# A hybrid encoder layer on eight cores: the preceding sequence half computed token-major, its chunk columns turned by transposing DMAs

**Trace summary.** One profiled execution on the slowest core, in us unless ns is written; L12 is line 12 of the kernel. 1 busy time (PEld: TensorE's weight loads), 2 busy tenths in 40 slices (PEclk: granted clock), 3 DMA queues, 4 the chain that ended last, 5 costly groups with the idle time before them and its releaser, 6 DMA issues.

```text
span 2080.0 us, 33500 instructions; the slowest of 8 cores (2058.3 to 2080.0 us)
## 1 busy us (share of the span) xinstructions
PE 1920.7 (92%) x10788; PEld 920.6 (44%) x10788; DVE 1129.2 (54%) x2064; ACT 643.5 (31%) x1111; POOL 250.2 (12%) x403
## 2 busy tenths in 40 slices
PE   2597585989999999999999999999999999999998
PEld 1264242434444444444444444444444444444443
DVE  7886777354464627481647355643657173825422
ACT  6583230411323132421432143323241234113211
POOL 6671010100111000100100011000100011000000
PEclk9799798989999999999999999999999999999999
DMA  8979788698679777536653567445654565364333
GB/s 229 207 187 225 201 163 192 122 200 221 226 216 216 201 226 242 162 119 206 203 203 126 178 223 203 146 159 203 202 172 141 191 225 176 110 204 160 139 127 130
DMA packets 123223, 383.89 MB, mean 185 GB/s; under 512 B 42672, under 2 KB 67632, under 8 KB 91696
## 3 DMA queue, kind: packets, MB, share of 16 engines
q1 hardware_dynamic: 107216, 333.77, 48.5%
q0 software_dynamic: 6480, 43.26, 13.4%
q10 hardware_dynamic: 9360, 4.72, 0.9%
HBM read 359.43 MB, written 62.13 MB: 203 GB/s over the span
## 4 chain that ended last, share of the span: by engine, by line
PE 81%; DMA 10%; DVE 3%; issue 2%; ACT 2%; POOL 0%; SPq 0%; DVEq 0%; ACTq 0%; POOLq 0%
PE ps L1024 27%; PE ps L1011 15%; PE ps L1194 14%; PE ps L1154 5%; PE ps L1128 5%; DMA xt_d<-arena 4%; PE ps L940 3%; PE ps L948 3%; PE ps L1135 2%; DMA arena<-w_f 2%; DMA arena<-norm_g 2%; PE ps L1001 1%; DMA arena<-x_prev 1%; DMA w_d<-arena 1%; PE ps L1182 1%
## 5 line engine op out<-in xcount | busy, mean ns | idle before, releaser
L1024 PE MATMUL ps<-arena 128*128 128x512 bf16 (+2 forms) x2848 | 623.5, 379 | 6.3 <-DMA arena<-w_f 3.5
L1024 PEld LDWEIGHTS ps<-arena 128*128 128x128 bf16 x2848 | 275.4, 98 | 329.9 <-issue 14.7
L1011 PE MATMUL ps<-arena 128*128 128x512 bf16 x1536 | 342.8, 382 | 5.7 <-DVE arena L1712 5.3
L1194 PE MATMUL ps<-arena 128*128 128x512 bf16 x1320 | 286.2, 379 | 0.0
L1214 ACT ACTIVATE arena<-arena 128x1024 bf16<-128x1024 f32 (+1 forms) x164 | 169.6, 1034 | 213.8 <-DVE arena L1849 132.9
L1011 PEld LDWEIGHTS ps<-arena 128*128 128x128 bf16 x1536 | 149.2, 98 | 185.0 <-issue 15.2
L1448 ACT ACTIVATE arena<-ps 128x512 f32<-128x512 f32 x176 | 104.2, 597 | 405.1 <-PE ps L1024 372.2
L798 POOL TENSOR_TENSOR arena<-arena 128x1 f32<-128x1 f32 x160 | 52.6, 329 | 1398.0 <-ACT arena L1214 1206.6
L1912 DVE TENSOR_TENSOR arena<-arena,ps 128x512 bf16<-128x512 f32 x176 | 119.6, 686 | 166.8 <-PE ps L1024 152.2
L1194 PEld LDWEIGHTS ps<-arena 128*128 128x128 bf16 x1320 | 128.7, 98 | 154.1
L1921 DVE TENSOR_TENSOR arena<-arena,ps 128x512 f32<-128x512 f32 x64 | 40.0, 683 | 265.0 <-PE ps L1194 260.5
(11 more groups left out here) (149 smaller groups left out, 1972.1 us busy)
## 6 DMA issues: line engine op xcount, KB each, us to landing
arena<-w_d SPq DMA_DIRECT2D x184, 1024.0 KB, 6.3
arena<-w_f POOLq DMA_DIRECT2D x33, 1024.0 KB, 13.1
w_d<-arena SPq DMA_DIRECT2D x24, 1024.0 KB, 11.8
arena<-w_d SPq DMA_DIRECT2D x34, 512.0 KB, 4.9
arena<-x_prev SPq DMA_DIRECT2D x32, 512.0 KB, 11.5
arena<-x_own SPq DMA_DIRECT2D x32, 512.0 KB, 6.6
out<-arena SPq DMA_DIRECT2D x32, 512.0 KB, 2.9
arena<-w_d SPq DMA_DIRECT2D x14, 768.0 KB, 6.0
```

The lines of the kernel that those rows point to most:

```text
L1011: t = pe.matmul(bank(key), w[:, k, i * 128:(i + 1) * 128], hTa[:, k, :], start=(k == 0), stop=(k == 7))
L1024: t = pe.matmul(bank(key)[:, t0:t1], w[:, k, ff * 128:(ff + 1) * 128], hTb[:, k, t0:t1], start=(k == 0), stop=(k == 7))
L1194: t = pe.matmul(bank(("d", tt, h, b)), act[:, f, b * 128:(b + 1) * 128], w[:, fi, :], start=(f == 0), stop=(f == NF - 1))
```

**Starting point.**

- time, median of 3: 2085.33 us (2082.07 to 2093.11)
- span of the profiled execution, slowest core: 2080.0 us (cores 2058.3 to 2080.0 us)
- TensorE busy: 1920.7 us, 92%
- VectorE / ScalarE / GpSimd busy: 1129.2 / 643.5 / 250.2 us
- TensorE busy, 0 to 250 us: 149.64 us
- TensorE busy, 250 to 450 us: 156.45 us
- TensorE busy, 450 to 600 us: 150.00 us
- TensorE by 40 slices (tenths): 2597585989999999999999999999999999999998
- granted clock by 40 slices: 9799798989999999999999999999999999999999
- DMA busy by 40 slices: 8979788698679777536653567445654565364333

**Reference program.**

```python
h    = rms_norm(x, norm1_g)
proj = h @ w_in                       # 1024 -> [u_A 1024 | v_A 1024 | x_B 512 | gate_A 1024 | gate_B 1024]
y_a  = gmlp_mixer(u_a, v_a, ...)      # spatial gating in 128-frame blocks
y_b  = s5_mixer(x_b, ...)             # 32 groups: 16 channels -> 64 complex states, scan over time, GELU, GLU
x    = x + (sigmoid(g_a) * (y_a @ w_branch_a) + sigmoid(g_b) * (y_b @ w_branch_b)) @ w_out
h2   = rms_norm(x, norm2_g)
x    = x + (silu(h2 @ w_ffn_gate) * (h2 @ w_ffn_up)) @ w_ffn_down
out  = rms_norm(x, norm_f_g)
```

**Change tried.** The preceding stage is written anew; the own tiles keep their code apart from the order in which tile 0 begins.

- Blocks of 128 preceding tokens. TensorE turns the raw f32 rows (`prev_columns`), ScalarE evicts them to bf16, and the turned block is now the stationary operand, so tokens come out on the partitions (`prev_input`). The norm's gain is folded into the x_B weights and its per-token factor into the eviction (`input_out`). No scaled rows are made.
- Chunks have 16 steps instead of 8. A quarter of the columns of 1024 tokens is turned on chip by one `dma_start_transpose`, 16 of them in all; the xt_d round trips of the preceding stage are gone. Two accumulating matmuls per group (R3b and R3) give the state columns, 64 per group of 1024 tokens.
- VectorE sums 16 units instead of 32; products with sine and cosine are kept apart and joined once after the swap matmul (`start_state`).
- Powers up to 15 steps are made by VectorE (MR twice as large), the output powers Om and the powers Pc and Ps by GpSimd.
- Weight casts of v and f start after the last table has left the ring; the v blocks of tile 1 run right after tile 0's first part, ahead of its GLU, and tile 0's y round trip is issued by ScalarE.

```diff
+NBLK = 32
+NSTEP = 16
+NUNIT = 16
+        def prev_columns(n):
+            free(("T", n, 0))
+            free(("T", n, 1))
+            pe.wait_ge(L_x[n // 4 % 2][n % 4], 16 * (n // 8 + 1))
+            for k in range(8):
+                t = pe.transpose(out=bank(("T", n, k // 4))[:, k % 4 * 128:(k % 4 + 1) * 128],
+                                 in_=xb2[:, n // 4 % 2, n % 4, k * 128:(k + 1) * 128], identity=ident_f)
+            t.then_inc(E_T, 1)
+        def prev_input(n):
+            free(("X", n))
+            pe.wait_ge(A_T, n + 1)
...
+            for k in range(8):
+                t = pe.matmul(bank(("X", n)), hT_ring[:, n % 4, k, :], wBg[:, k, :], start=(k == 0), stop=(k == 7))
+            t.then_inc(E_X, 1)
+        def prev_states(u):
...
+            for gi in range(8):
+                g = 8 * q + gi
+                o = bank(("S", u))[:, gi * 64:(gi + 1) * 64]
+                pe.matmul(o, R3b[:, g, :], U_prev[:, g, 0:64], start=True, stop=False)
+                t = pe.matmul(o, R3[:, g, 0:128], U_prev[:, g, 64:128], start=False, stop=True)
+            t.then_inc(E_R, 1)
+        def prev_chunks(i):
+            sync.wait_ge(A_X, 8 * i + 8)
+            for q in range(4):
+                if i:
+                    sync.wait_ge(E_R, 4 * (i - 1) + q + 1)
+                sync.dma_start_transpose(out=U_prev[:, 8 * q:8 * q + 8, :],
+                                         in_=X_prev[i % 2][:, 8 * q:8 * q + 8, :, :].rearrange("p g s h -> p (g s h)")
+                                         ).then_inc(L_up[q], 16)
...
-            if i == 6:
-
-                g.wait_ge(E_kt, 8)
-                g.wait_ge(A_O, 1)
-                cast(0, ("wB",), ("v", 0), ("v", 1))
-
         for b in range(4):
             norm(n_norm1(0, b))
-        g.wait_ge(E_x, 4 * NTILES)
-        cast(0, ("f", 0), ("f", 2))
+        g.wait_ge(V_pc, 1)
+        stretch_powers()
+        g.memset(mark, 0.0).then_inc(P_pc, 1)
+        g.wait_ge(E_kt, 8)
+        g.wait_ge(A_O, 1)
+        cast(0, ("v", 0), ("v", 1), ("f", 0))
+        g.wait_ge(S_k, 32)
+        cast(0, ("f", 1))
         for b in range(4):
             v_rstd(0, b)
-        cast(0, ("f", 3), ("f", 4), ("f", 5))
+        cast(0, ("f", 2), ("f", 3), ("f", 4), ("f", 5))
...
+FIRST_ORDER = (("v", 0), ("v", 1), ("sw", 0), ("v", 2), ("R", 0), ("f", 0), ("v", 3), ("R", 1), ("f", 1), ("R", 2), ("f", 2),
+               ("R", 3), ("f", 3), ("Y", 0), ("f", 4), ("Y", 1), ("sp", 0), ("f", 5), ("Y", 2), ("sp", 1), ("Y", 3),
+               ("sp", 2), ("sp", 3))
+        for b in range(4):
+            v_block(1, b)
         glu(0)
```

More of the change, by code:

```diff
@@ L412, in build_program, with count_v, count_extra @@
[L412 to L417, removed]
+    def count_v(tt, b):
+        for h in range(2):
+            count_bank(("v", tt, b, h), A_v, 8 * tt + 2 * b + h + 1)
+    def count_extra(what, u):
+        if what == "S":
+            count_bank(("S", u), V_s, s_prev(u, 2))
+        elif what == "MR":
+            for i in range(8):
+                if u == 0:
+                    count_bank(("MR", i), A_Rd, i + 1)
+                else:
+                    count_bank(("MR", 8 + i), A_R, 9 + i)
+        elif what == "bias":
@@ L418, in build_program @@
             for h in range(2):
                 count_bank(("bias", h), V_bias, 4 * h + 4)
-    for u in range(8):
-        count_bank(("KT", u), A_kt, u + 1)
-    count_load(("wB", 0), E_x, 4 * NTILES + 4)
+        elif what == "KT":
+            count_bank(("KT", u), A_kt, u + 1)
+        elif what == "xB":
+            count_bank(("x", 0, u), A_xt, u + 1)
+    for k in range(NSTEP + 4):
+        if k < NSTEP:
+            for n in (2 * k, 2 * k + 1):
+                for h in range(2):
+                    count_bank(("T", n, h), A_T, n + 1)
+        elif k in (NSTEP + 2, NSTEP + 3):
+            for b in (2 * (k - NSTEP - 2), 2 * (k - NSTEP - 2) + 1):
+                count_bank(("n", n_norm1(0, b)), A_ev, n_norm1(0, b) + 1)
+        for what, u in STEP.get(k, ()):
+            count_extra(what, u)
+        if 1 <= k <= NSTEP:
+            for n in (2 * k - 2, 2 * k - 1):
+                count_bank(("X", n), A_X, n + 1)
@@ L434, in build_program @@
             count_bank(("Y", 0, k), A_y, k + 1)
+        elif what == "v":
+            count_v(0, k)
+        elif what == "sw":
+            for j in range(2):
+                count_bank(("sw", j), V_s, s_start(2))
         else:
             count_sp(0, k)
+    for b in range(4):
+        count_v(1, b)
     count_glu(0)
@@ L535, in slot @@
     def slot(key):
-        return ring[:, load_no[key] % NRING, :]
+        return ring[:, (load_no[key] + NRING - 1) % NRING, :]
     def w_at(key, b=512):
@@ L590, in store @@
                            in_=xb2[:, tt % 2, b, :]).then_inc(S_o[b], 16)
-        for b in range(4):
-            load_prev(0, b)
+        sync.dma_start(out=ident_f, in_=c_ident_f[:, :]).then_inc(L_idf, 16)
+        for n in range(4):
+            load_prev(n)
+        sync.dma_start(out=kbc, in_=k_bc[:, :, :]).then_inc(L_bc, 16)
+        for n in range(4, 8):
+            load_prev(n)
         sync.dma_start(out=ident_bf, in_=c_ident_bf[:, :]).then_inc(L_id, 16)
[L595 to L598, removed]
         sync.dma_start(out=wstage, in_=k_ws[:, :, :]).then_inc(L_ws, 16)
@@ L822, in cast @@
                 g.dma_start(out=slot(key)[:, 0:size], in_=w_f[s, :, 0:size]).then_inc(landed[key][0], 16)
[L824 to L849 removed]
+        n_gen = 0
@@ new lines, in count, with prev_rstd, rsqrt2 @@
+        def count(t):
+            nonlocal n_gen
+            n_gen += 1
+            t.then_inc(P_gen, 1)
+        def prev_rstd(k):
+            ns = slice(2 * k % 8, 2 * k % 8 + 2)
+            g.wait_ge(A_psq, 2 * k + 2)
+            if k >= 4:
+                g.wait_ge(A_X, 2 * k - 6)
+            rsqrt2(rs_p[:, ns], ms_p[:, ns]).then_inc(P_pn, 2)
+        def rsqrt2(out, ms):
+            nonlocal n_rs
+            n_rs += 1
+            g.tensor_tensor(out=out, in0=ms, in1=epsc.to_broadcast([128, 2]), op=ALU.add).then_inc(P_rs, 1)
+            g.wait_ge(P_rs, n_rs)
+            return g.tensor_tensor(out=out, in0=out, in1=nhalf.to_broadcast([128, 2]), op=ALU.pow)
@@ new lines, in output_powers @@
+        def output_powers(hf, ks):
+            gs = slice(16 * hf, 16 * hf + 16)
+            for k in ks:
+                j = (k - 1) % 4
+                count(g.tensor_tensor(out=tmo[:, :, 16 * j:16 * j + 16], in0=Z2[:, gs],
+                                      in1=Pi_[:, 15 - k, gs].unsqueeze(2).to_broadcast([128, 16, 16]), op=ALU.mult))
+                count(g.tensor_tensor(out=Om[:, gs, 16 * k:16 * k + 16], in0=Z1[:, gs],
+                                      in1=Pr[:, 15 - k, gs].unsqueeze(2).to_broadcast([128, 16, 16]), op=ALU.mult))
+                if j == 3:
+                    o = Om[:, gs, 16 * k - 48:16 * k + 16]
+                    g.wait_ge(P_gen, n_gen)
+                    count(g.tensor_tensor(out=o, in0=o, in1=tmo, op=ALU.add))
+                    g.wait_ge(P_gen, n_gen)
@@ new lines, in stretch_powers @@
+        def stretch_powers():
+            k = 1
+            while k < 15:
+                w = min(k, 15 - k)
+                yr, yi = (p[:, :, k:k + 1].to_broadcast([128, 32, w]) for p in (Pc, Ps))
+                xr, xi = (p[:, :, 1:1 + w] for p in (Pc, Ps))
+                m1, m2 = (c[:, 0:32 * w].rearrange("p (g k) -> p g k", k=w) for c in (a1, a2))
+                count(g.tensor_tensor(out=m1, in0=xr, in1=yr, op=ALU.mult))
+                count(g.tensor_tensor(out=m2, in0=xi, in1=yi, op=ALU.mult))
+                g.wait_ge(P_gen, n_gen)
+                count(g.tensor_tensor(out=Pc[:, :, k + 1:k + 1 + w], in0=m1, in1=m2, op=ALU.subtract))
+                g.wait_ge(P_gen, n_gen)
+                count(g.tensor_tensor(out=m1, in0=xr, in1=yi, op=ALU.mult))
+                count(g.tensor_tensor(out=m2, in0=xi, in1=yr, op=ALU.mult))
+                g.wait_ge(P_gen, n_gen)
+                count(g.tensor_tensor(out=Ps[:, :, k + 1:k + 1 + w], in0=m1, in1=m2, op=ALU.add))
+                g.wait_ge(P_gen, n_gen)
+                k += w
@@ new lines, in pool_program @@
+        g.wait_ge(P_set, 6)
+        g.wait_ge(L_g, 16)
+        g.wait_ge(L_wBg, 16)
+        for k in (5, 6, 7):
+            g.tensor_scalar(out=wBg[:, k, :], in0=wBf[:, k, :], scalar1=g1T[:, k:k + 1], scalar2=None,
+                            op0=ALU.mult).then_inc(P_wB, 1)
+        for k in range(NSTEP):
+            prev_rstd(k)
+            if k == 0:
+                g.wait_ge(L_bc, 16)
+                g.tensor_scalar(out=Z1, in0=C1, scalar1=sgn, scalar2=None, op0=ALU.mult).then_inc(P_Z, 1)
+                g.tensor_scalar(out=Z2, in0=C2, scalar1=-1.0, scalar2=None, op0=ALU.mult).then_inc(P_Z, 1)
+            if 3 <= k <= 6:
+                convert((("d", 0, 0), ("d", 0, 1), ("d", 0, 2), ("d", 1, 0))[k - 3])
+            if k == 9:
+                g.wait_ge(V_mr, 4)
```

(160 more changed lines are left out.)

610 lines of the change are left out of this document (236 added, 374 removed), and 8 rows, old and new, of the table STEP.

**Estimate beforehand.** Transfers removed, less what is added, were to carry the sum in the first 450 us: -45 + 15 = -30, then +10, +5 and -20, giving -35 us. Predicted 2050 us, between 2022 and 2088.

**Outcome.** The kernel now needs 1.4% more time.

The changed kernel is slower: 2120.9 us against 2084.56 us before (medians), and the ratio is 1.0141, 95% interval 1.0088 to 1.0194. One of the four executions after, 2305.2 us, ran in a slower state with a lower granted clock on one die, and every ratio here leaves such executions out: the other three have a median of 2115.46 us. The profiled execution has a span of 2113.9 us on its slowest core.

A forecast was written before the change was run, and what follows sets the result against it.

The forecast's parts named there:

- a gain of 20 us: Start of tile 0: tile 1's v blocks and the y round trip overlap and casts start earlier, -20 us.
- The stage's gain: Preceding stage: VectorE's start state expected near 215 us instead of 252, a gain not expected to survive whole.
- The f32 transposes: Preceding stage, TensorE: 256 at 0.21 us instead of 0.09, 31 us more work, nearly all in idle time, 10 us charged.
- The sixteen transposing DMAs: Preceding stage, added transfers: 3.2 us each from issue to landing, overlapping other work, counted as 15 us.
- 15 us of net gain at the end: First 450 us: -45 us for removed round trips, +15 transposing DMAs, +10 f32 transposes, +5 table work.
- The casts start earlier: Tile 0's weight casts begin sooner, one of the reasons given for the -20 us.
- what would hold the gain back: Tile 0's weights are still cast by DMA, and the chain waits for one until 444 us.
- The stated way to the slower side: Casts of v and f delayed to 240 us or more: the 444 us wait 20 us later, 2105 us; slower 0.12.

**Why the prediction was wrong.**

It said 2050 us, 35 us less than before; the kernel took 2120.9 us in the median, and the ratio to the kernel before is 1.0141 (1.0088 to 1.0194).

**The main cause is the move of tile 1's v blocks ahead of tile 0's GLU.** The prediction gave that move, with the overlap of y's round trip and earlier casts, a gain of 20 us. It is a loss. With those blocks alone put back behind the output projection, the new preceding stage kept, the ratio to the kernel before fell from 1.0141 (1.0088 to 1.0194) to 0.9991 (0.9969 to 1.0013), 1.5% or some 31 us. The median start of gate and up went from 418.2 to 395.9 us, that of tile 0's down projection from 516.9 to 483.4 us. Three things were overlooked:

- *The filler has inputs of its own.* The blocks need tile 1's turned rows and v weights read back from DRAM. On core 0 TensorE waited 12.3 us for these weights and started the blocks at 317.29 us. By then y was back: its read was issued at 309.6 us and took 7.0 us to land. The gap to be filled had closed before the filler came. Each block then passed through ScalarE, VectorE and GpSimd before the next was evicted, the last three 5.75 us apart.
- *In-order programs carry the delay to others.* GpSimd stood idle 63 us for the statistics of the first of these blocks, with the GLU and merge casts behind it: the GLU weights were cast at 343.89 us, against 264.97 us in the kernel before (core 0). The transfers were at 0.38 of their time from 300 to 350 us, against 0.90 with the blocks put back. ScalarE's GELU of y stood behind the same blocks and ran at 341.8 us on that core. With the casts moved ahead of the rstd (the reciprocal root that GpSimd makes of a block's statistics), the GLU still started at 349.5 us, and waited 11.4 us for that GELU. So moving the casts alone brought no clear gain, 1.011 (1.0081 to 1.014); the down projection started 7.9 us earlier, of the 33.5 us that putting the blocks back gives.
- *The blocks were of use where they stood.* In the kernel before they run while the gate weights and the chunk columns of tile 1 are on their way. Taking them away from there saved next to nothing: from the start of the GLU to gate and up it is 67.5 us without them and 68.6 us with them put back (medians). The chain of core 0 of the kernel before (start us, us):

```profile
379.91 3.45 PE ps L940 x16
...
383.81 10.36 PE ps L940 x48
394.17 12.10 PE ps L1024 x56
```

L940 is the v block, L1024 gate and up. In the changed kernel the chain of the same core passes through the round trip of the chunk columns, 36 us:

```profile
406.02 6.92 PE ps L1052 x32
...
413.69 31.51 DMA xt_d<-arena
445.26 4.49 DMA arena<-xt_d
...
450.90 15.23 PE ps L1123 x64
```

TensorE has 64 matmuls of gate and up to do meanwhile, 17.5 us; it waits 8.7 us for their weight casts and then 9.9 us for the columns.

**The stage's gain was foreseen, and nearly right in size.** The prediction had the start state 37 us earlier (215 against 252 us); it came 32 us earlier in the median of the cores (217.8 against 249.7 us), and the last sum 51 us earlier (194.6 against 246.0 us). Two terms behind it were mis-sized, in opposite directions. The f32 transposes cost less than the 0.21 us estimated from an f32 matmul of 112 columns:

```profile
L1146 PE MATMUL ps<-arena 128*128 128x128 f32 x256 | 36.6, 303 | 39.0 <-DMA arena<-x_prev 38.7 <-issue 0.3
```

36.6 us for 256 are 0.14 us each. The sixteen transposing DMAs, counted at 15 us in all, cost more: the first four alone held SyncE's queue, and the loads of preceding blocks behind them, for 37 to 49 us on the eight cores.

**That the lead would reach the end was the second wrong step.** Apart from the 20 us for the v blocks, the prediction counted 15 us of net gain at the end. With tile 1's v blocks put back there were 52 us of lead at the last sum, 24 us at the first f matmul, none at the GLU (327.3 against 321.8 us), and 0.1% at the end, within the uncertainty.

The traces show where the first half goes. In the kernel before, tile 0's own v blocks run from 203.0 to 238.0 us, ahead of the last sum; in the changed kernel from 201.7 to 240.8 us, behind it (first start and last end, medians). So they had no lead to pass on. "The casts start earlier" was wrong for them: on core 0 both v halves were cast at 145.02 us before and at 191.26 us after. They wait for the tables to leave the weight ring, which ScalarE's copy of the output powers did at 181.2 us on that core, and then stand behind GpSimd's making of the powers Pc and Ps, which ended at 190.8 us. The transfers were at 0.49 and 90 GB/s meanwhile, from 150 to 200 us, against 1.07 and 218 GB/s before. No run cast them earlier. Of the 24 us at the first f matmul, 10 us were left when VectorE ended its scans of tile 0 (290.2 against 300.2 us, medians), and none at the GLU, which waited 25.0 us for y on core 0, against 16.1 us before; the cause of that part is open.

The prediction named the weight casts as what would hold the gain back. With seven eighths of the copies of tile 0's weights and of their later loads left out, the down projection started 17.6 us earlier and the ratio fell to 0.9873 (0.9826 to 0.992), so the volume of weight traffic costs time here; how much of it the kernel before pays as well was not measured. Moving the squares of tile 1's rows behind tile 0's last v block and reordering the f casts, with the v blocks put back, brought nothing (1.0006, 0.9986 to 1.0026), so that was not it.

**The stated way to the slower side was near, but not it.** It had the casts of v and f start at 240 us or later and so delay the rest. The casts of v started at 191 us; what came late were those behind f.

**The granted clock is not a cause of its own.** On core 0 it was 0.69 from 300 to 350 us with the v blocks put back and 0.77 with them in front, and the first kernel is the faster one. Behind that it was higher with the blocks put back, 1.00 against 0.89 from 350 to 400 us; a share of the loss that comes by way of the clock once the gaps are there isn't excluded.

**What to carry to other kernels.**

Before work is moved into a gap, list what it waits for and, on every engine that it passes through, what stands behind it in program order: here four v blocks held up the weight casts on GpSimd and a GELU on ScalarE that the very next matmul needed. Ask also what the work covered where it stood. And a stage made shorter hands its lead on only if the next stage's inputs can be fetched earlier too: here the v casts waited for the ring and for GpSimd's own work, and tile 0's first blocks started within 2 us of where they started before. So count a lead at the first work of the next stage, and not only at the last work of the shortened one.

**What the hardware showed beyond this.**

Four transposing DMAs of 128 x 1024 bf16, issued by SyncE while preceding blocks and GpSimd's casts from DRAM to DRAM were in flight, held its queue for 32 to 61 us, depending on the core and the run, and the loads behind them with it; issued six blocks later, for 26 to 34 us. Later groups of four in the same kernels took 5 to 14 us, and those that turn the own rows in the kernel before 3.2 us each to land. The core on which it took 61 us was the slowest of its run, with a span of 2092.8 us beside 2047.8 us. The Trainium skill, DMA: Bandwidth & Descriptors, section Issuing engines are not separate DMA queues, says that starting DMAs from several engines saves only the sequencer's time to initiate them, usually small relative to the DMA itself. The trace differs for this case: four issues took SyncE 40.27 us at 47.40 us, where one of them took 19.5 us in the median from issue to landing.
